# A two-layer mixer and expert kernel: row scaling moved from GpSimd to VectorE inside the gather, and one wait for each expert matrix

**Trace summary.** How to read it: one execution, slowest core, us unless ns; L and a number is a source line. 1 busy time by engine, 2 the same in 40 slices (tenths; PEclk the granted TensorE clock), 3 DMA queues, 4 the chain that set the end, 5 groups by cost and what they waited for, 6 DMA issues and landing times.

```text
span 1402.1 us, 22844 instructions
## 1 busy us (share of the span) xinstructions
PE 1248.3 (89%) x9024; PEld 984.2 (70%) x9025; DVE 644.4 (46%) x1270; ACT 435.5 (31%) x571; POOL 590.0 (42%) x273
## 2 busy tenths in 40 slices
PE   6799999999986788889979999999999589798884
PEld 2788999999974455555538989999998455455552
DVE  0275887351245332222352858773156642323225
ACT  0344433445512111112134442444562111212111
POOL 0697976676832100000035978677886120000000
PEclk7799999999996899999989999999999699999997
DMA  9876575657753699998937567656365639979990
GB/s 350 327 282 238 203 271 209 240 181 271 284 201 127 239 422 422 422 421 338 389 124 263 206 214 280 246 182 240 130 223 199 240 156 424 422 293 427 419 403 30
DMA packets 113828, 384.06 MB, mean 274 GB/s; under 512 B 4640, under 2 KB 4896, under 8 KB 104544
## 3 DMA queue, kind: packets, MB, share of 16 engines
q1 hardware_dynamic: 111776, 371.82, 69.4%
q0 software_dynamic: 1984, 11.27, 2.1%
HBM read 382.03 MB, written 1.05 MB: 273 GB/s over the span
## 4 chain that ended last, share of the span: by engine, by line
PE 70%; DMA 13%; DVE 9%; ACT 3%; issue 2%; SPq 2%; POOL 1%; DVEq 0%; ACTq 0%
PE bank L1346 33%; PE bank L1527 14%; DMA ring<-in_w 10%; PE bank L1550 7%; PE bank L1343 6%; PE bank L1507 3%; PE bank L1319 2%; DVE x_tok L896 2%; DMA ring<-in_w_in 1%; PE bank L1490 1%; PE bank L1422 1%; ACT w_hi L617 1%; DMA ring<-in_w_gate 1%; PE bank L1482 1%; DVE bank L832 1%
## 5 line engine op out<-in xcount | busy, mean ns | idle before, releaser
L478 POOL TENSOR_TENSOR w_lo<-ring,w_hi 128x1024 fp32r<-128x1024 f32 x224 | 545.6, 2477 | 450.9 <-ACT w_hi L617 445.9
L617 ACT ACTIVATE w_hi<-ring 128x1024 fp32r<-128x1024 f32 x224 | 224.8, 1052 | 396.4 <-DMA ring<-in_w_in 191.9
L1346 PE MATMUL bank<-u_hi,w_hi 128*128 128x256 f32 x1152 | 332.5, 289 | 14.3 <-DVE u_lo L913 11.4
L1346 PE MATMUL bank<-u_lo,w_hi 128*128 128x256 f32 x1152 | 327.5, 284 | 0.0
L1346 PE MATMUL bank<-u_hi,w_lo 128*128 128x256 f32 x1152 | 327.4, 284 | 0.0
L1527 PE MATMUL bank<-ring,shared 128*64 128x256 f32 x2240 | 262.9, 395 | 51.4 <-issue 34.6
L1527 PEld LDWEIGHTS bank<-ring,shared 128*64 128x64 f32 x2240 | 181.9, 143 | 143.6 <-issue 65.0
L1346 PEld LDWEIGHTS bank<-u_hi,w_hi 128*128 128x128 f32 x1152 | 222.7, 193 | 25.2 <-DVE u_lo L913 9.0
L1346 PEld LDWEIGHTS bank<-u_lo,w_hi 128*128 128x128 f32 x1152 | 222.8, 193 | 1.1 <-issue 1.0
L1346 PEld LDWEIGHTS bank<-u_hi,w_lo 128*128 128x128 f32 x1152 | 222.7, 193 | 0.0
L832 DVE SCALAR_TENSOR_TENSOR bank<-shared,chan_sb,bank 128x256 f32<-128x256 f32 x464 | 184.0, 480 | 0.4 <-DVE shared L1021 0.2
(11 more groups left out here) (219 smaller groups left out, 1534.1 us busy)
## 6 DMA issues: line engine op xcount, KB each, us to landing
ring<-in_w SPq DMA_DIRECT2D x96, 2048.0 KB, 14.6
ring<-in_w_in SPq DMA_DIRECT2D x28, 2048.0 KB, 9.8
ring<-in_w_ada SPq DMA_DIRECT2D x24, 2048.0 KB, 8.8
ring<-in_w_gate SPq DMA_DIRECT2D x12, 2048.0 KB, 8.9
ring<-in_w_branch SPq DMA_DIRECT2D x12, 2048.0 KB, 8.0
ring<-in_w_o SPq DMA_DIRECT2D x4, 2048.0 KB, 8.8
shared<-in_rows POOLq DMA_DIRECT2D x3, 1024.0 KB, 5.1
row_buf<-in_rows POOLq DMA_DIRECT2D x3, 1024.0 KB, 7.3
```

The lines of the kernel that those rows point to most:

```text
L478: nc.gpsimd.tensor_tensor(w_lo[:, u % RAW, chunk(c), :], w_raw(u)[:, chunk(c), :], w_hi[:, m % 2, chunk(c), :], ALU.subtract).then_inc(w_l ...
L617: nc.scalar.activation(w_hi[:, m % 2, chunk(c), :], w_raw(u)[:, chunk(c), :], ACT.Copy).then_inc(w_hi_ready, 1)
L1346: ins = mm(banks[i][:, j * T:(j + 1) * T], w[:, k, at_m * P:(at_m + 1) * P], a[:, k, :], **flags)
```

**Starting point.**

| | before |
|---|---|
| median of 3 runs (lowest to highest) | 1405.37 us (1404.73 to 1405.46) |
| the profiled execution: its time, its span | 1403.9 us, 1402.1 us |
| mean granted TensorE clock | 0.946 of full speed |
| TensorE, VectorE, ScalarE, GpSimd busy | 89%, 46%, 31%, 42% |
| expert matrices, median time from issue to landing | 14.6 us |
| DMA rate in four slices in a row of the first expert stage (491 to 631 us) | 422 GB/s |
| L1527 (w1 and w3 products): idle time of TensorE just before them | 51.4 us, 34.6 of it "issue" |
| L1220 (VectorE copies a block's columns, x35): median, longest | 427 ns, 2341 ns |
| L896 (VectorE, one 128 x 1024 pass over residual rows): the undisturbed one in the chain | 1.21 us |

**Computes.**

```python
u = x * (1.0 + scale2) + shift2
# grouped_moe: top-1 group, top-2 experts in it, 16 experts of width 512
xb = tokens of expert e                       # gathered, sorted by expert
h = jax.nn.silu(xb @ w1[e]) * (xb @ w3[e])
out_block = h @ w2[e]
h = sum over a token's experts of gate * out_block
x = layer_norm(ALPHA * x + gate2 * h, ln2_g, ln2_b)
```

**Change tried.** GpSimd no longer touches the residual rows. VectorE multiplies and adds them in four passes of 128 x 1024, one ahead of each of its four copies of the gather; it waits for the rows and for the split of the residual first. Three small operations on the modulation (layer 0 only) and the clearing of `slot_gate` now stand ahead of the gather copies, and not behind them. On TensorE an expert no longer waits for its three matrices together: each product waits, in every block, for its own.

```diff
@@ gpsimd
                 filled(pool, l, ("turn2", KD // 2 - 1))
-                after_drain(pool, l, ("gather", KD - 2))
-                after_drain(pool, l, ("gather", KD - 1))
-                pool.wait_ge(rows_in, 48 * l + 48)
-                alone(pool)
-                for v in range(2):
-                    for t in range(TT):
-                        if v:
-                            pool.wait_ge(x_step, 2 * TT * l + t + 1)
-                        nc.gpsimd.tensor_tensor(x_tok[:, t, :], x_tok[:, t, :], row_buf[:, v, :],
-                                                (ALU.mult, ALU.add)[v]).then_inc(x_step, 1)
@@ vector
+                if l < DEPTH - 1:
+                    then(l, v.tensor_tensor(fold[:], mod[:, SCALE1, :], chan_all(l + 1, LNP_B), ALU.mult))
+                    then(l, v.tensor_tensor(mod[:, SHIFT1, :], mod[:, SHIFT1, :], fold[:], ALU.add))
+                    then(l, v.tensor_tensor(mod[:, SCALE1, :], mod[:, SCALE1, :], chan_all(l + 1, LNP_G), ALU.mult))
+                then(l, v.memset(slot_gate[:], 0.0))
+                dve.wait_ge(x_lo_ready, TT * (l + 1))
+                dve.wait_ge(rows_in, 48 * l + 48)
                 for k in range(1, KD, 2):
+                    row, t = k // 4, k // 2 % TT
+                    if row:
+                        dve.wait_ge(x_step, 2 * TT * l + t + 1)
+                    v.tensor_tensor(x_tok[:, t, :], x_tok[:, t, :], row_buf[:, row, :],
+                                    (ALU.mult, ALU.add)[row]).then_inc(x_step, 1)
                     filled(dve, l, ("gather", k))
                     drain(v.tensor_scalar(sorted_ch[:, k, 0:SLOTS], bank(l, ("gather", k))[:], mod[:, SCALE2, k:k + 1],
                                           mod[:, SHIFT2, k:k + 1], ALU.mult, ALU.add))
...
-                if l < DEPTH - 1:
-                    then(l, v.tensor_tensor(fold[:], mod[:, SCALE1, :], chan_all(l + 1, LNP_B), ALU.mult))
-                    then(l, v.tensor_tensor(mod[:, SHIFT1, :], mod[:, SHIFT1, :], fold[:], ALU.add))
-                    then(l, v.tensor_tensor(mod[:, SCALE1, :], mod[:, SCALE1, :], chan_all(l + 1, LNP_G), ALU.mult))
-
-                v.memset(picked[:].bitcast(F32), 0.0)
-                then(l, v.memset(slot_gate[:], 0.0))
+                then(l, v.memset(picked[:].bitcast(F32), 0.0))
@@ tensor, expert(l, pair, q)
-                    for i in range(3):
-                        s = s0 + i
+                    def matrix_in(s):
                         pe.wait_ge(unit_in[s], 16 * (pair + (LOADS_BEFORE[l][s] + MIX[l][s] + 1 + (s < NEXT))))
                     n = pe.value_load(blocks_i[0:1, bass.ds(e, 1)], min_val=1, max_val=T // BLOCK)
                     with pe.Fori(0, n) as i:
...
                         for s, ps, ready in ((s0, ps_h1, h1_ready), (s0 + 1, ps_h3, h3_ready)):
+                            matrix_in(s)
                             w = slot(s)
...
                         pe.wait_ge(turned_ready, b + 1)
+                        matrix_in(s0 + 2)
                         w = slot(s0 + 2, KE)
```

**Estimate beforehand.** The prediction took the loads of the matrices to bound both expert stages. Layer 0 was to gain 16 us (start 6, end 10) and layer 1 20 (9.6, 8 and the start), 36 in all: 1369 us, range 1358 to 1385.

**After the run.** New time over old: 0.972, so faster.

The changed kernel takes 1364.97 us (median of 4 runs, 1361.3 to 1367.4) against 1405.05 us (median of 4, 1402.85 to 1405.46): a ratio of 0.972, 95% interval 0.9706 to 0.9735, so 39 us faster. The profiled execution took 1367.4 us, with a span of 1365.7 against 1402.1.

The account below looks back on a forecast made before the run.

Parts of the forecast that it names:

- one picture in it: End of layer 0: with separate waits, the w1 and w3 products, combine and transposes are done when w2, the last matrix, lands.
- the loads bound the expert stages: Both expert stages: an expert's 6 MB at 422 GB/s take 14.9 us, its block 12 to 13 us of TensorE.
- the first block starts 6 us earlier in layer 0 and 2 in layer 1: Start of each stage: without GpSimd's passes slowing VectorE, the first product comes 6 us earlier in layer 0, about 2 in layer 1.
- the moved passes cost 0.3 us: Gather: the row passes on VectorE, 1.21 us each, fit into 1.15 us gaps between gather copies and cost some 0.3 us.
- 10 us are gained behind the last landing of layer 0: End of layer 0: work that followed the last landing, at 636.9, is done by then with separate waits, saving 10 us.
- 9.6 us of a starved queue: Layer 1, 1223.2 to 1292.5: four experts' loads take 69.3 us where 59.7 would do; slots freed in time save 9.6.
- 8 us behind the last landing: End of layer 1: expert 14's successor ends 28 us after expert 14's landing and would end 14.9 + 5 after it, saving 8.
- The term of 18 us: Layer 1 without its earlier start: 9.6 us of starved queue and 8 us at the end, together.
- the earlier start gives 8 us: Start of both stages: 6 us in layer 0 and about 2 us in layer 1, taken together.
- a slower TensorE might eat the gain: All 35 blocks: more frequent stops make products take 8.81 us, not 7.1, giving 1413 us; chance of slower by over 0.2%: 0.04.

**Why the prediction was right, and what its terms measured.**

The main cause of the 39 us is the wait for each matrix at the product that reads it, in place of one wait for all three matrices of an expert: alone, with the row passes left on GpSimd, it made the kernel 30 us faster (1374.0 us; ratio 0.9789, 0.9773 to 0.9805). Moving the row passes to VectorE, alone, made it 9 us faster (1395.24 us; 0.9933, 0.9917 to 0.995). The forecast was 1369 us, in a range of 1358 to 1385; 1365 was measured. The mechanism was right; one picture in it was wrong and two terms were a little too small, as said below. An expert stage is the time from the first expert product of a layer to the end of its last w2 product; a pair is the w1 and w3 products of one block of tokens.

- That the loads bound the expert stages: shown for the kernel with one wait. With the row passes on VectorE and one wait for three matrices, the stages took 254.9 and 242.6 us; with every expert load cut to half, they took 231.4 and 218.1, and there one wait and separate waits gave the same stages to 0.1 us. So the separate waits buy only what the queue of loads had cost. They do not buy all of it: the changed kernel's stages of 244.1 and 224.0 us are still 12.7 and 5.9 longer than those with half loads. In layer 1 its TensorE stops for a load only four times, all behind 1303 us and 4.8 us in all; ahead of that TensorE itself, with no stop, sets the pace. In the stretches that are bound the queue moved 422 GB/s. The Trainium skill's page "DMA: Bandwidth & Descriptors" (Where 436 GB/s comes from) has 435 GB/s for what the ports into on-chip memory carry, and the trace comes to 97% of that. The same section has some 358 GB/s as what binds loads from HBM, and these loads ran faster: the measurement decides.
- That the first block starts 6 us earlier in layer 0 and 2 in layer 1: the idle time ahead of the first product fell from 10.68 to 4.44 us and from 6.09 to 4.12, so 6.2 and 2.0. The reason given, GpSimd's passes slowing VectorE, is shown: with those passes gone, but three small operations on the modulation and the clearing of the gate back behind the gather, two of the operations took 0.17 us where they had taken 2.23 and 2.26, and the gap was 5.05 us. The Trainium skill's page "SBUF — State Buffer" (Who interferes with whom) says that a VectorE instruction with two inputs in on-chip memory contends with a GpSimd instruction that reads there, and that the port pair that the two share is an exclusive lock. The trace agrees: 2.23 us is nearly one GpSimd pass of 2.34, and the clearing of a 128x256 tile beside the passes took its 0.27 us as ever.
- That the moved passes cost 0.3 us: no cost shows. The last gather copy ends 0.84 to 0.85 us behind the last gather product in both kernels.
- That 10 us are gained behind the last landing of layer 0, where one wait had left both products of expert 12, the sums and the transposes to be made behind its w2: the stage became 10.8 us shorter. TensorE in the kernel before, behind the landing of w2 at 636.86:

```profile
638.10 7.13 PE L1527 MATMUL bank<-ring,shared 128*64 128x256 f32 x64 [2.58 <-issue]
...
647.96 3.65 PE L1550 MATMUL bank<-ring,shared 128*64 128x512 f32 x16 [0.26 <-ACT shared L726]
...
691.34 7.13 PE L1527 MATMUL bank<-ring,shared 128*64 128x256 f32 x64 [1.04 <-issue]
```

  The w2 product came 11.1 us behind the landing of w2. One picture in that step was wrong: TensorE was to wait for w2, with the other products done. It all but never waits for w2: the idle time ahead of the w2 product is 0.25 to 0.29 us in the changed kernel, and 0.25 to 0.26 with half loads. It stops for w1 and w3, 0.7 to 1.25 us each, and by the time that it has added up and transposed, w2 is there. The last stop of layer 0 is for w3 of expert 12, and w2 of the same expert is multiplied 6.4 us behind that landing. If w2 lands 5 us behind w3 (an estimate: 2 MB at 422 GB/s), some 1.5 of the 11.1 us remain. The step also took the blocks behind that landing to be TensorE's alone; the stop of 1.04 us at 691.34, ahead of the last expert, is gone as well, which makes up the rest of the 10.8 us to within some tenths. The trace does not name what that stop waited for.
- That layer 1 gives 9.6 us of a starved queue and 8 us behind the last landing, 18 together: with the separate waits alone the stage of layer 1 became 19.3 us shorter, with the whole change 20.0. That TensorE comes early enough to keep the queue full is shown by the windows from the expert with two blocks on, first before, then after, where that expert runs from 1197 to 1224 us (the last column is GB/s):

```profile
1223.20:1292.50 69.30, 63.46 (x444) 36.71 (x444) 21.07 (x49) 13.62 (x24) 0.00 (x0) 0.98 0.88 358
...
1174.00:1234.00 60.00, 57.53 (x420) 32.88 (x418) 19.66 (x44) 11.79 (x21) 0.00 (x0) 1.00 1.01 422
1234.00:1303.60 69.60, 67.13 (x486) 37.60 (x482) 24.02 (x54) 14.79 (x25) 0.00 (x0) 1.00 1.01 421
```

  Before, 358 GB/s where 422 would do are 10.5 us without work. The term of 18 us was too small by about 2.
- That the earlier start gives 8 us: the row passes alone gave 9.4. The stage of layer 1 also became 1.4 us shorter, 1.0 of it in its first pair, which behind a shorter stop took 8.81 us and not 9.81.
- That a slower TensorE might eat the gain, the prediction's strongest way to a slower kernel: it went the other way. Before, six pairs behind a stop of 2.6 us took 8.5 to 8.8 us and not 7.1, and the first pair of each stage 9.2 and 9.8; after, only those first pairs are long, 8.8 us each. In a stretch that the queue bounds that should be worth nothing, as TensorE waits there anyway; behind the last landing of layer 1 it is 1.7 us of the gain.

Which of the three waits counts: with w1 and w3 again waited for together ahead of the expert, and only w2 apart, the kernel took 1380.43 us. So w2's own wait is worth some 15 us (1395.24 to 1380.43) and that of w1 and w3 another 15.6. The second part is larger than the one product, 3.7 us a stage, that comes to stand behind the landing: TensorE's longer stops grow to 2.7 and 2.8 us, three pairs behind them take 8.7 to 8.8 us, and the queue in layer 1 fell to 393 GB/s for 81 us.

What stays open: the change does two things with the wait, it takes it apart and moves it behind the load of the block count and the entry of the loop. No run has one wait for three matrices inside the loop. Behind a landing the place of the wait is worth 1.2 us (1.24 us to the first product before, 0.04 after), so it can be a small part of the gain at each last landing; what it is worth over a stage was not measured. Why the rest of the launch took 2.6 us longer in the profiled execution stays open too. It is within the spread of the runs (1361.3 to 1367.4 us), and 1.5 us of it lie ahead of the end of layer 0's gather products (451.3 us before, 452.8 after); as two other kernels with the moved passes end these at 450.9 and 451.0 us, the moved passes are not the reason.

**What to carry to other kernels.**

Where loads in a ring bound a stage, and the engine that reads them is nearly as busy as the queue, wait for each tile just ahead of the product that reads it: the products run while the next tiles land, and their slots come free sooner, which keeps the queue full behind an expert with more work. Read the worth from the last landing that the engine waits for (what stands behind it) and from the GB/s of the stretches in which the queue falls below its rate. In this kernel the separate waits were worth 30 us, and nothing once the loads were half as long. An engine off the critical path can still cost time at a hand-over: look for tiny operations that take as long as another engine's large one beside them.

**What the runs showed of the hardware.**

- The granted clock of TensorE behind a stop. The kernel before, windows of the pair behind the stop of 2.64 us at 1353.28, first its beginning, then its end, and of a pair behind a stop of 2.63 us at 1293.64:

```profile
1353.20:1357.00 3.80, 3.72 (x20) 2.72 (x22) 0.99 (x2) 0.00 (x0) 0.00 (x0) 0.56 1.01 431
1357.00:1362.00 5.00, 5.00 (x47) 3.70 (x44) 0.00 (x0) 0.38 (x1) 0.00 (x0) 0.99 0.97 405
...
1294.00:1300.60 6.60, 6.60 (x64) 5.06 (x60) 0.55 (x2) 0.38 (x1) 0.00 (x0) 1.00 1.00 425
```

  Two stops of the same length came out differently: behind one the clock was mostly at its lower level (0.56 of full speed in the mean, where 1.2 GHz is 0.5) and the pair took 8.81 us, behind the other it stayed at 2.4 GHz and the pair took 7.13. Behind stops of 1.1 to 1.25 us in the changed kernel every product of 32 took 3.67 us.
- A wait that stands ahead of a loop and has to stop costs its restart. Before, TensorE's first product followed the landing by 1.24 us (landing at 636.86, product at 638.10), with the load of the block count and the entry of the loop behind the wait; with the wait inside the loop it followed by 0.04 us (627.21 and 627.25). With half loads, where the matrices were there, the same wait ahead of the loop left no stop in either stage.
